# A chunk pitch of 2056 bytes instead of 2048 for the split activations of a two-block transformer kernel

## The edit

A chunk takes 514 elements of four bytes instead of 512; the last two of each are not used. The eight chunks then start 0, 8, 16, ... 56 bytes past a multiple of 64 bytes from the start of the tensor. The tensor as a whole grows by 64 bytes per partition. The matmul over a whole chunk takes its first 512 columns.

```diff
+H_PITCH = 2 * TOK + 2
...
-        h_split = sb("h_split", 2 * KC * TOK, F32R)
+        h_split = sb("h_split", KC * H_PITCH, F32R)
...
-        h_sides = h_split[:, :].rearrange("p (j e t) -> p j e t", e=2, j=KC)
+        h_both = h_split[:, :].rearrange("p (j c) -> p j c", j=KC)[:, :, 0:2 * TOK]
+        h_sides = h_both.rearrange("p j (e t) -> p j e t", e=2)
         hi3, lo3 = h_sides[:, :, 0], h_sides[:, :, 1]
...
-                        mm(bank[b][:, :], whi3[w][:, k, :], h_split[:, k * 512:(k + 1) * 512], k == 0, False, True)
+                        mm(bank[b][:, :], whi3[w][:, k, :], h_both[:, k, :], k == 0, False, True)
```

## What the kernel has to compute

```python
def swiglu_ffn(h, w_in, w_out):            # h: 256 x 1024, w_in: 1024 x 5632, w_out: 2816 x 1024
    g, u = jnp.split(h @ w_in, 2, axis=-1)
    return (jax.nn.silu(g) * u) @ w_out

# first block, in each of two layers: ffn, then a convolution or attention mixer, then ffn
h = modulate_pre(x, g[0, 0], mod[:, 0, 0], mod[:, 0, 1])
y = swiglu_ffn(h, ffn_w_in[layer, 0], ffn_w_out[layer, 0])
x = gated_post_add(x, y, g[0, 1], mod[:, 0, 2], 0.5)
...
# second block, in each of two layers: ffn, then two recurrent mixers side by side, then ffn
h = h + HALF * _swiglu(_rmsnorm(h, ffn1_norm[l]), ffn1_w_in[l], ffn1_w_out[l])
...
h = h + HALF * _swiglu(_rmsnorm(h, ffn2_norm[l]), ffn2_w_in[l], ffn2_w_out[l])
```

## Where the time went without the edit

| | before |
|---|---|
| median of 3 runs | 2358.82 us (2358.11 to 2360.41) |
| profiled execution, span from first to last instruction | 2357.1 us |
| TensorE matmul busy | 2296.6 us, 97% |
| TensorE weight load busy | 2040.9 us, 87% |
| VectorE busy | 1750.5 us, 74% |
| ScalarE busy | 1277.3 us, 54% |
| mean granted TensorE clock | 0.996 |
| read from memory | 477.41 MB, 203 GB/s |

### Its profile

How to read it: one execution, slowest core, us unless ns; L and a number is a source line. 1 busy time by engine, 2 the same in 40 slices (tenths; PEclk the granted TensorE clock), 3 DMA queues, 4 the chain that set the end, 5 groups by cost and what they waited for, 6 DMA issues and landing times.

```text
span 2357.1 us, 44764 instructions
## 1 busy us (share of the span) xinstructions
PE 2296.6 (97%) x16568; PEld 2040.9 (87%) x16568; DVE 1750.5 (74%) x2782; ACT 1277.3 (54%) x1949; POOL 30.5 (1%) x71
## 2 busy tenths in 40 slices
PE   7999999999999999999999999999999999999998
PEld 7888988888888768888889998988888899989887
DVE  6898889887988777767667675766676676857666
ACT  5456464454445566446446573654464466646444
POOL 0000000000000000000000000000000000000000
PEclk9999999999999999999999999999999999999999
DMA  8897859977988315765555441555555554515553
GB/s 330 294 330 247 314 196 320 314 252 285 326 315 287 111 61 185 236 201 165 189 187 183 146 156 45 170 186 188 191 174 189 190 174 131 165 39 178 197 188 124
DMA packets 131445, 480.66 MB, mean 204 GB/s; under 512 B 14720, under 2 KB 14896, under 8 KB 130912
## 3 DMA queue, kind: packets, MB, share of 16 engines
q1 hardware_dynamic: 128448, 467.62, 58.4%
q0 software_dynamic: 2848, 10.93, 1.4%
HBM read 477.41 MB, written 1.07 MB: 203 GB/s over the span
## 4 chain that ended last, share of the span: by engine, by line
PE 85%; DVE 5%; ACT 4%; issue 3%; DMA 2%; SPq 0%; DVEq 0%; ACTq 0%; POOLq 0%; POOL 0%
PE bank L604 84%; DMA ring<-weights 2%; ACT work L1456 1%; ACT w_hi L1456 1%; PE bank L633 1%; DVE w_lo L2124 1%; DVE y L2158 1%; ACT h_split L1456 1%; DVE y L2314 1%; PE bank L1259 0%; DVE work L2557 0%; DVE x L2319 0%; ACT y L1456 0%; DVE x L2418 0%; PE bank L895 0%
## 5 line engine op out<-in xcount | busy, mean ns | idle before, releaser
L604 PE MATMUL bank<-h_split,w_hi 128*128 128x256 f32 (+1 forms) x5344 | 1148.9, 335 | 11.6 <-DVE h_split L2204 3.9
L2124 DVE TENSOR_TENSOR w_lo<-ring,w_hi 128x1024 fp32r<-128x1024 f32 x715 | 870.9, 1222 | 332.0 <-ACT w_hi L1456 330.7
L1456 ACT ACTIVATE w_hi<-ring 128x1024 fp32r<-128x1024 f32 x726 | 766.2, 1058 | 608.7 <-PE bank L604 506.1
L604 PEld LDWEIGHTS bank<-h_split,w_hi 128*128 128x128 f32 x5344 | 900.2, 191 | 102.2 <-issue 7.2
L604 PE MATMUL bank<-h_split,w_lo 128*128 128x256 f32 x3896 | 747.8, 283 | 0.5 <-DVE w_lo L2124 0.5
L604 PEld LDWEIGHTS bank<-h_split,w_lo 128*128 128x128 f32 x3896 | 612.1, 191 | 25.3 <-DVE w_lo L2124 0.9
L1456 ACT ACTIVATE work<-bank 128x512 f32<-128x512 f32 (+1 forms) x266 | 154.6, 586 | 323.2 <-PE bank L604 292.1
L604 PE MATMUL bank<-w_hi,act_hi 128*128 128x512 f32 x704 | 275.5, 391 | 0.2 <-DVE act_lo L2226 0.2
L604 PE MATMUL bank<-w_lo,act_hi 128*128 128x512 f32 x704 | 275.0, 391 | 0.0
L604 PE MATMUL bank<-w_hi,act_lo 128*128 128x512 f32 x704 | 274.0, 389 | 0.0
L2158 DVE CUSTOM_DVE_ANT_0 y<-ring,v_first 128x1024 f32<-128x1024 f32 x160 | 189.3, 1219 | 1.8 <-DMA ring<-weights 1.7
(11 more groups left out here) (227 smaller groups left out, 1558.7 us busy)
## 6 DMA issues: line engine op xcount, KB each, us to landing
ring<-weights SPq DMA_DIRECT2D x886, 512.0 KB, 4.9
work<-cmp POOLq DMA_DIRECT2D x8, 512.0 KB, 6.6
sq<-rows POOLq DMA_DIRECT2D x6, 512.0 KB, 7.3
work<-lora POOLq DMA_DIRECT2D x2, 1024.0 KB, 6.0
x<-x_in SPq DMA_DIRECT2D x1, 1024.0 KB, 5.7
out<-y SPq DMA_DIRECT2D x2, 512.0 KB, 2.6
const_sb<-consts POOLq DMA_DIRECT2D x1, 726.0 KB, 8.4
v_first<-c_in SPq DMA_DIRECT2D x1, 512.0 KB, 3.7
```

The lines of the kernel that those rows point to most:

```text
L604: return nc.tensor.matmul(out, lhsT, rhs, start=start, stop=stop, skip_group_check=skip)
L1456: return nc.scalar.activation(out, in_, f, bias=bias, scale=scale, **kw)
L2124: tt(w_lo[q % SLOTS][:, :], ring[n % RING][:, c * HALF:(c + 1) * HALF], w_hi[q % SLOTS][:, :].bitcast(F32), ALU.subtract).then_inc(halves_ ...
```

## Expected

TensorE, busy for 97% of the span, was taken to bound the kernel; 2358.8 us plus 1.2 us for starts off a 64-byte boundary, with next to no gain, made 2360 us, between 2350 and 2375.

## On the chip

The edit cost 0.51% of the run time.

The changed kernel takes 2370.35 us (median of 4 runs, 2368.86 to 2372.97) against 2358.47 us before in the same runs: a ratio of 1.0051, with a 95% interval of 1.0037 to 1.0066. It is 11.9 us slower. The span of the profiled execution is 2369.2 us, 12.1 us longer than before. The granted clock is the same (0.995 against 0.996), and so are the instructions and the bytes moved.

A forecast was written before the change was run, and what follows sets the result against it.

The forecast's parts named there:

- The weights, the transfers and the other tiles do not change: Everything outside the split activations' chunks: taken as unchanged, with no time added for it.
- Starts off a 64-byte boundary cost a little, perhaps 1.2 us: TensorE streams of split activations: about 8085 of 9240 start off the boundary; likely cost a third of 3.6 us.
- The difference between faster and slower blocks follows what else runs, not the address: Eight 512-column matmuls on TensorE take 1.81 us in one block, 1.84 in another; next to no gain expected from new offsets.
- At most 10 us to be saved: TensorE's 2448 whole-chunk matmuls of 512 columns: if all became fast ones, 4 ns each, at most 10 us.
- The way to a slower end, 2 ns on each of 8085 starts off the boundary, 2375 us: Starts off the boundary hold TensorE's stream several columns: 16 us more, 2375 us; chance of over 0.2% slower, 0.32.
- ScalarE's and VectorE's writes cost no more: Both write the chunks as before, in same-size pieces; waiting for them costs TensorE only a few us in all.

## Looking back

### Why the prediction was right in its range and wrong in its reason

The change made the kernel slower by 0.5% (2370.35 against 2358.47 us) because the two stationary tiles of the down projections, act_hi and act_lo, came to lie 64 bytes later, behind the longer tensor, while the weights streamed past them stayed where they were. TensorE starts these matmuls 230 to 236 ns apart instead of 227, which sums to 11.5 us over 2111 of them. With only those two tiles moved by 64 bytes and the old pitch, the kernel took 2372.49 us; with the new pitch and the tiles moved on to 256 bytes, 2358.36 us.

- **"The weights, the transfers and the other tiles do not change."** This is the step that failed. The contents of the other tiles do not change; their addresses do, by 64 bytes for all that lies behind, and the prediction put no cost on that and gave no reason. With the old pitch and 64 unused bytes behind the tensor the kernel took 2370.99 us against 2358.9.
- **Starts off a 64-byte boundary cost a little, perhaps 1.2 us.** There is no such cost to be seen: with the new pitch and all other tiles at their old distance the kernel took 2359.16 us against 2358.9, a ratio of 1.0001 with an interval of 0.9992 to 1.001. The small size was right, but as a sum of larger terms of both signs: in the changed kernel 7.0 us more in the 512-column streams, 9.0 us less in the 256-column ones, 1.7 us more where the chunks are stationary. In rows of matmuls alone, both operands at 32 bytes gave 226.7 ns, no more than at 64.
- **The difference between faster and slower blocks follows what else runs, not the address.** Half right. The traces bear out what ran before: in the kernel before, at the same distance between the operands modulo 256 bytes, 69 rows of eight that follow a down projection keep to 227 ns from the first, by their medians (1.81 us), and 230 that follow 256-column streams begin with 233 and 236 ns and reach 227 at the sixth (1.84 us). But the address counts as well: with the new pitch, on the third chunk the 512-column matmuls went from 228 to 241 ns.
- **At most 10 us to be saved.** The bound left out the 256-column streams, taken as fixed at 119 ns. With each half of weights written 76 bytes off or in place, by its use, many of them fell to 113 ns (the last five of each eight behind the whole chunks, and all rows of 24), and the kernel took 2338.49 us, 20.7 us less than before in the same runs.
- **The way to a slower end, 2 ns on each of 8085 starts off the boundary, 2375 us.** The time came near it by another road. The pitch alone does not do it.
- **ScalarE's and VectorE's writes cost no more.** Right: their pieces into the chunks were at most 4 ns longer (494 to 498 ns in one group), and TensorE's idle time ahead of the chunks' streams against w_hi went from 11.6 to 13.9 us.

The measured 2370.35 us lies inside the range of 2350 to 2375 us by luck: the range was widened towards slower for a reason that the runs refute, and the largest chance, 0.46, stood on a change of under 0.2%, where 0.5% was measured. The forecast of 2360 us was right for the change as argued, the pitch alone, and missed what moved with it.

The Trainium skill, "SBUF — State Buffer", section "Who interferes with whom", gives TensorE one read port for the streamed operand and an independent one for weight loads, and says that TensorE never waits on anyone. Taken to hold between TensorE's own two reads as well, that would leave the places of the operands without effect. The runs disagree with that reading: with nothing else running, 512 columns took 226.7 or 233.3 ns by a distance of 0 or 64 bytes alone. Whether the two reads are what collides is not shown.

### What to carry to other kernels

When a tensor changes its size, every tensor behind it moves, and on TensorE that is a change of its own: keep padding to a multiple of 256 bytes, or put the pad where nothing behind it shifts, before a time is put down to the layout that was meant. Where TensorE sets the time, the place of the stationary tile against the streamed one, modulo 256 bytes, is worth a sweep for each width; here one offset suits 512 columns and another suits 256, and writing each weight tile at the offset of its use gave 0.9%. Judge an offset in the kernel itself: a row needs some matmuls before it falls into its rhythm, and one offset can hold more than one. With the weight halves 64 bytes off, 12 of 19 like rows of 24 matmuls held 113.3 ns and 7 held 117.8.

### What the runs showed of the hardware that was not expected

The distance from one fp32r matmul's start to the next depends on how far apart its two operands lie in the on-chip memory. At a distance of 0 and of +64 bytes (the stationary operand ahead), moving both operands together, by 32 to 192 bytes at 0 and by 32 to 128 at +64, changed the mean by at most 1.5 ns; moving the stationary one on by 256 bytes, or by multiples of it up to 8 KB, left it the same. In rows of alike matmuls at the full granted clock, 512 columns took 226.7 to 240.0 ns and 256 columns 113.3 to 122.4 ns (once 131.0), with no rule of more or less by distance that these runs show; distances of 0 and +64 bytes are best for one width and poor for the other.

The distance modulo 256 bytes is not the whole rule. 256 columns took 113.4 ns with the stationary operand moved by 88 bytes and 120.0 with the streamed one moved by 168. And one distance has more than one lasting rhythm: at 64 bytes, rows of 24 in the kernel settled at 113.3 or at 117.8 ns, which went with what ran before them, and rows of 192 stayed at 117.8. A row needed up to ten matmuls to settle. What in the memory or in the weight load makes it so was not tried further. Whether a matmul's own weights or the next ones count is open; in rows of two distances by turns three of four figures went with the next.

The Trainium skill, "TensorE: Matmul & The Clock Gate", section "Back-to-back issue gap", states about 216 ns for 512 columns, N/2.4 and 2.5 ns more, for a matmul by itself, and about 131 ns as the sustained figure in a stream of weight loads and matmuls. No row here of 512 columns with a weight load for each fp32r matmul settled below 226.7 ns.
